# Placing VectorE's convolution taps, ScalarE's exponentials and TensorE's value units differently in a two-block transformer kernel on 8 cores

## The chip, the cores and the metric

One Trainium2 chip; the same program runs on 8 cores. Each core computes the first block in full (all 256 rows, or the 208 that it needs later) and of the second block its own 32 rows; no data passes between cores. The metric is the device time in microseconds of the slowest core. A core has TensorE (matmul, written PE; its weight loads are written PEld), VectorE (DVE), ScalarE (ACT), GpSimd (POOL) and SyncE (SP, which issues DMAs). Each engine takes its own instructions in order and waits on semaphores for the others.

## What is computed

Two blocks over x of 256 x 1024 in float32. The parts that the change touches:

```python
def conv_module(u, dw_w, dw_b, ln_g, ln_b, pw_w):
    a, gt = jnp.split(u, 2, axis=-1)
    v = a * jax.nn.sigmoid(gt)
    v = lax.conv_general_dilated(v, dw_w[:, None, :], ...) + dw_b   # depthwise, 31 taps
    v = jax.nn.silu(layer_norm(v, ln_g, ln_b))
    return v @ pw_w
def hybrid_mixer(h, ...):
    ... = jnp.split(h @ w_in, SPLIT_POINTS, axis=-1)
    conv_out = conv_module(u_conv, ...)
    nsa_out = nsa_attention(q, kc, vc, ks, vs, kw, vw, gates, ...)   # 16 heads, 3 branches
    y = sigmoid(g_conv) * conv_out + sigmoid(g_attn) * nsa_out
    return y @ w_out
def first_block(x, mem, ...):
    x = x + hybrid_mixer(rms_norm(x), ...)
    x = x + cross_attention(rms_norm(x), mem, ...)   # 4 heads
    x = x + swiglu(rms_norm(x), ...)
    return rms_norm(x)
def second_block(x, ...):
    a_out = spatial_gating(gelu(u_a), gelu(v_a), ...)      # layer norm of v_a, then mixing
    b_out = dilated_attention(q, k, v)                     # 8 heads
    x = x + concat(rms_norm(a_out), rms_norm(b_out)) @ w_out
    x = x + peer(rms_norm(x), ...)    # 8 heads x 16 experts a token, rows gathered
    return rms_norm(x)
```

## The kernel before

**Weights.** All weights of both blocks come as a stream of 128 x 1024 "units" through a ring of four slots. SyncE loads a unit (L1041); ScalarE rounds it to a high part (`hi`, L1219), VectorE subtracts to get the rest (`lo`, L1673: the "residual"), and TensorE multiplies three times with the parts. A unit's slot is free for rounding again when the unit four places before it has been used. `hi_to(n)` and `lo_to(n)` bring ScalarE and VectorE up to unit n - 1. Since every engine's list is in order, where a `hi_to` or `lo_to` stands sets what it waits behind. The units in order: 6 for keys of the memory, 16 `uconv` (even: value, odd: gate of a channel block), 2 `kc`, 2 `vc`, 8 `q`, 2 `ks`, 2 `kw`, 1 `gates`, 4 `v`, 16 `gattn`/`gconv`, 2 `xkb` (keys), 4 `xv` (values), 16 `pwout` (8 pointwise units, 8 of the output), then the rest.

**Convolution.** ScalarE takes the sigmoid of a gate unit (L1308), VectorE multiplies (`glu`, L1735), which frees TensorE's bank. Of the 31 taps of the 8 channel blocks ScalarE does the first (`first_tap`, L1300) and VectorE the other 30: 240 instructions at L1746, each adding onto the block's accumulator, so that a tap waits for the one before it of the same block. `some_taps(n)` issues the next n. Before, blocks were taken two at a time, alternating. `some_taps` stands at many places in VectorE's list; how many taps go where is written by hand.

**Attention loop.** For 8 pairs of heads TensorE does the transpositions of the even head (L623), the scores of the next pair (L611), half a gate unit (L413 to L415), the transpositions of the odd head, the other half, the values (L640) and the next gate unit; all gate units use one PSUM bank, which `gate_copy` (L1372, ScalarE) frees. VectorE adds the bias and takes the maximum (`nsa_bias`, L1771), ScalarE takes the exponentials (`nsa_exp`, L1351), VectorE scales (`nsa_scale`, L1792) and weighs (`nsa_weigh`, L1802), and ScalarE copies the transposed weights out (L1380).

**Behind the loop.** VectorE ends the taps, and adds the last two channel blocks to the channel sum (L1844, L1845; the first six are added by GpSimd, L1137 to L1142). TensorE averages it over channels (L691), VectorE subtracts the mean (L1851) and squares (L1855), TensorE averages the squares (L696), ScalarE takes the root, VectorE the reciprocal (L1692) and the normalizing product (L1861), ScalarE the SiLU (L1415) and the rounding (L1421), VectorE the residual of the operand (L1866) for the first pointwise unit. GpSimd multiplies attention by its gate, one instruction of 128 x 2048 (L1147). `mixed_chunk` and `mixed_rest` (L1875 to L1881) then make the operand of the output units.

**Second block.** TensorE's list around the change: value units 0 and 1, the scores (L914), wait for the layer norm `va_normed` (VectorE, L2105), the spatial mixing (L923), value unit 2, transposition of the mixed rows (L928), value unit 3, transposition of the probabilities (L934), output projection (L946), attention values (L967). In the end expert rows are gathered by 64 indirect DMAs of GpSimd (L1208) into 16 slots, with VectorE's dots (L2233), ScalarE's GELU (L1640), coefficients (L2239, L2240) and TensorE's sums (L1028).

## Time and profile before

| | us |
|---|---|
| median of 3 runs (774.35 to 778.29) | 774.83 |
| the profiled execution | 776.53 |
| its span on the slowest core (the others 756.3 to 769.6) | 774.6 |
| TensorE busy | 644.6 (83%) |
| VectorE busy | 564.3 (73%) |
| ScalarE busy | 376.3 (49%) |
| GpSimd busy | 146.7 (19%) |

A busy TensorE is not TensorE at its peak, since matmuls are pipelined and their ends are modelled. In the timelines a row gives the start, the length of the merged instructions, engine, line, operation, what is written and read, shapes, the count, and in brackets the idle time before it with what ended it. In a run of instructions the starts are closer together than the lengths say, as one overlaps the next.

### The profile page before, as it was taken

How to read it: one execution, taken by the hardware profiler on the slowest of the kernel's cores; microseconds unless marked ns; L12 is line 12 of the kernel's file. 1: busy time of each engine (PE TensorE's matmuls, PEld its weight loads, DVE VectorE, ACT ScalarE, POOL GpSimd, SP SyncE). 2: the span in 40 equal slices, each digit the busy share in tenths (PEclk: the TensorE clock that was granted, in tenths of full speed). 3: DMA queues.
4: the chain of work that ended last, by engine and by line, in shares of the span. 5: the costliest groups of instructions: out<-in, count | busy, mean ns of one | idle time of the engine just before them, and what ended most of it. 6: DMA issues, size and time to landing. Idle time of an engine off the chain costs nothing.

```text
span 774.6 us, 11991 instructions; the slowest of 8 cores (756.3 to 774.6 us)
## 1 busy us (share of the span) xinstructions
PE 644.6 (83%) x4468; PEld 542.1 (70%) x4468; DVE 564.3 (73%) x1273; ACT 376.3 (49%) x745; POOL 146.7 (19%) x175
## 2 busy tenths in 40 slices
PE   8899999988899679996999999999999985232424
PEld 7799999867777569985977898989887753100001
DVE  2569989799999997653755888877888845764332
ACT  3665544776867836445545655445456552200001
POOL 2110120010010220000110111110003214877740
PEclk9999999999999979996999999999999999555555
DMA  7766697344332426575444799999873856999992
GB/s 223 221 198 178 197 273 245 109 133 119 99 98 85 137 82 189 190 185 160 139 142 129 229 311 297 298 312 282 282 212 127 252 166 222 302 324 329 326 331 104
DMA packets 44586, 159.49 MB, mean 206 GB/s; under 512 B 5520, under 2 KB 6128, under 8 KB 44144
## 3 DMA queue, kind: packets, MB, share of 16 engines
q1 hardware_dynamic: 27168, 96.35, 40.6%
q0 software_dynamic: 17360, 62.37, 25.1%
q8 instruction: 36, 0.59, 0.3%
q14 instruction: 22, 0.18, 0.1%
HBM read 156.31 MB, written 1.21 MB: 203 GB/s over the span
## 4 chain that ended last, share of the span: by engine, by line
PE 53%; DVE 20%; DMA 11%; POOL 7%; ACT 4%; issue 4%; another core or an unknown queue 0%; SPq 0%; POOLq 0%; ACTq 0%; DVEq 0%
PE bank L420 11%; POOL arena L1208 7%; DVE arena L1746 6%; PE bank L413 5%; PE bank L414 5%; PE bank L415 5%; PE bank L422 5%; PE bank L706 4%; PE bank L707 4%; PE bank L708 4%; DVE ring_lo L1673 4%; DMA ring_raw<-in_stream 3%; DMA arena<-in_ev,arena 3%; DMA arena<-in_eu,arena 3%; DVE arena L1802 3%
## 5 line engine op out<-in xcount | busy, mean ns | idle before, releaser
L1673 DVE TENSOR_TENSOR ring_lo<-ring_raw,ring_hi 128x1024 fp32r<-128x1024 f32 x177 | 216.5, 1228 | 77.6 <-ACT ring_hi L1219 76.0
L1219 ACT ACTIVATE ring_hi<-ring_raw 128x1024 fp32r<-128x1024 f32 (+1 forms) x179 | 186.3, 1046 | 131.5 <-DMA ring_raw<-in_stream 41.3
L413 PE MATMUL bank<-operand_parts,ring_hi 128*128 128x256 f32 x488 | 142.4, 292 | 3.9 <-DVE ring_lo L1673 3.5
L414 PE MATMUL bank<-operand_parts,ring_hi 128*128 128x256 f32 x488 | 139.4, 286 | 0.0
L415 PE MATMUL bank<-operand_parts,ring_lo 128*128 128x256 f32 x488 | 139.2, 285 | 0.0
L420 PE MATMUL bank<-operand_parts,ring_hi 128*128 128x416 f32 x416 | 130.0, 375 | 0.6 <-DVE operand_parts L1915 0.6
L422 PE MATMUL bank<-operand_parts,ring_lo 128*128 128x208 f32 x416 | 107.9, 259 | 0.0
L413 PEld LDWEIGHTS bank<-operand_parts,ring_hi 128*128 128x128 f32 x488 | 95.0, 195 | 11.7 <-issue 8.2
L1746 DVE SCALAR_TENSOR_TENSOR arena<-arena 128x256 f32<-128x256 f32 x240 | 100.5, 477 | 3.0 <-ACT arena L1300 2.7
L1028 PE MATMUL bank<-arena 128*32 128x256 f32 x256 | 34.1, 633 | 73.5 <-DVE arena L2240 34.4
L414 PEld LDWEIGHTS bank<-operand_parts,ring_hi 128*128 128x128 f32 x488 | 95.1, 195 | 0.3
L415 PEld LDWEIGHTS bank<-operand_parts,ring_lo 128*128 128x128 f32 x488 | 95.0, 195 | 0.0
L420 PEld LDWEIGHTS bank<-operand_parts,ring_hi 128*128 128x128 f32 x416 | 79.7, 191 | 3.4 <-issue 1.0
L422 PEld LDWEIGHTS bank<-operand_parts,ring_lo 128*128 128x128 f32 x416 | 81.0, 195 | 0.9
L1028 PEld LDWEIGHTS bank<-arena 128*32 128x32 f32 x256 | 6.7, 141 | 100.8 <-DMA arena<-in_ev,arena 82.6
L2233 DVE CUSTOM_DVE_ANT_0 arena<-arena 128x1024 f32<-128x1024 f32 x32 | 39.2, 1227 | 47.2 <-issue 23.4
L706 PE MATMUL bank<-ring_hi,hidden_hi 128*128 128x512 f32 (+1 forms) x128 | 51.1, 400 | 0.2 <-DVE hidden_lo L2020 0.2
L707 PE MATMUL bank<-ring_lo,hidden_hi 128*128 128x512 f32 (+1 forms) x128 | 50.4, 394 | 0.0
L708 PE MATMUL bank<-ring_hi,hidden_lo 128*128 128x512 f32 (+1 forms) x128 | 50.2, 393 | 0.0
L1640 ACT ACTIVATE arena<-arena,second_stats 128x4 f32<-128x4 f32 x8 | 2.4, 298 | 84.2 <-DVE arena L2233 78.0
L1208 POOL DMA_INDIRECT arena<-in_ev,arena x32 | 38.1, 1192 | 13.1 <-issue 8.5
L1351 ACT ACTIVATE arena<-arena,row_max 128x128 f32<-128x128 f32 (+1 forms) x96 | 37.5, 394 | 0.8 <-DVE row_max L1771 0.6
(361 smaller groups left out, 1066.5 us busy)
## 6 DMA issues: line engine op xcount, KB each, us to landing
ring_raw<-in_stream SPq DMA_DIRECT2D x179, 512.0 KB, 4.8
arena<-in_late POOLq DMA_DIRECT2D x32, 512.0 KB, 7.5
arena<-bias_rows POOLq DMA_DIRECT2D x8, 384.0 KB, 4.2
arena<-in_memT SPq DMA_DIRECT2D x2, 512.0 KB, 7.7
arena<-in_xT POOLq DMA_DIRECT2D x1, 1024.0 KB, 7.5
arena<-in_xr POOLq DMA_DIRECT2D x1, 1024.0 KB, 14.7
arena<-in_w POOLq DMA_DIRECT2D x2, 512.0 KB, 18.5
arena<-in_memT POOLq DMA_DIRECT2D x1, 1024.0 KB, 6.6
```

The costliest lines, as they stand in the source:

```text
L413: pe.matmul(out, wh, xh, start=start, stop=False, **kw)
L414: pe.matmul(out, wh, xl, start=False, stop=False, **kw)
L415: return pe.matmul(out, wl, xh, start=False, stop=stop, **kw)
L420: pe.matmul(bank[b][:, 0:2 * N], w_hi[:, slot, c0], own_parts[:, c, :, :].rearrange("p a n -> p (a n)"), start=c == 0, stop=False, skip_gr ...
L422: return pe.matmul(bank[b][:, 0:N], w_lo[:, slot, c0], own_hi[:, c, :], start=False, stop=c == KC - 1, skip_group_check=True)
L706: pe.matmul(o, xh[:, t0], w_hi[:, slot, n0], start=start, stop=False, skip_group_check=True)
L707: pe.matmul(o, xh[:, t0], w_lo[:, slot, n0], start=False, stop=False, skip_group_check=True)
L708: return pe.matmul(o, xl[:, t0], w_hi[:, slot, n0], start=False, stop=stop, skip_group_check=True)
L1208: pool.indirect_dma_start(slots[:, g % SLOTS, :], None, eu_d if kind == "up" else ev_d, bass.IndirectOffsetOnAxis(ap=expert[:, n:n + 1], a ...
L1219: act.activation(w_hi[:, slot, 0:n], raw[:, slot, 0:n], ACT.Copy).then_inc(hi_ready, 1)
L1673: dve.tensor_tensor(w_lo[:, slot, 0:n], raw[:, slot, 0:n], (raw if n == 1 else w_hi)[:, slot, 0:n].bitcast(F32), ALU.subtract)\
L1746: dve.scalar_tensor_tensor(cacc[:, c, :], vconv[:, c, k:k + S], dw[:, c, k:k + 1], cacc[:, c, :], ALU.mult, ALU.add)\
```

## The change

Taps: the order becomes two interleaved streams, even blocks and odd blocks, the even one seven taps ahead; they begin two units sooner (at the first `glu`), six instead of four go beside four of the `q` units, 16 instead of 8 stand ahead of the attention loop, fewer in the loop, more behind it. ScalarE: `first_tap` of a block stands ahead of the next rounding, and the even head's exponentials ahead of the gate copy. VectorE in the loop: the second residual of a pair stands ahead of the odd head's scale. TensorE: the second key unit stands ahead of the channel sum, two of the four value units ahead of the variance; in the second block a value unit stands ahead of the spatial mixing. The squares of the convolution go from VectorE to ScalarE, the gating product from GpSimd to VectorE in eight pieces. At the end the coefficients of a batch follow its own dots. The core of the diff:

```diff
+        EARLY_TAPS = 7
+        STREAMS = [[(c, k) for c in range(odd, KC, 2) for k in range(1, CONV_W)] for odd in range(2)]
+        TAPS = STREAMS[0][:EARLY_TAPS]
+        for _a, _b in itertools.zip_longest(STREAMS[0][EARLY_TAPS:], STREAMS[1]):
+            TAPS += [_t for _t in (_a, _b) if _t]
...
             project_cols(U["xkb"], 0, ("xkb", 0), O_XV, parts=mem_parts)
+            project_cols(U["xkb"] + 1, 1, ("xkb", 1), parts=mem_parts)
             pe.wait_ge(csum_done, 1)
             drained(4)
             pe.matmul(bank[4][:, 0:S], ones[:], csum, start=True, stop=True).then_inc(conv_sum, 1)
-            project_cols(U["xkb"] + 1, 1, ("xkb", 1), parts=mem_parts)
+            for t in range(TT):
+                take(2 + t, ("xv0", t))
+            for j in range(2):
+                row_unit(U["xv"], j, 2, parts=mem_parts)
             take(5, "cvar")
...
-            for j in range(4):
+            for j in range(2, 4):
                 row_unit(U["xv"], j, 2, parts=mem_parts)
...
+            own_row_unit(U["v2"], 2, 4)
             pe.wait_ge(va_normed, 1)
...
-            own_row_unit(U["v2"], 2, 4)
+            own_row_unit(U["v2"], 3, 4)
             pe.wait_ge(mix_rows_ready, 1)
...
-            own_row_unit(U["v2"], 3, 4)
...
-            pool.wait_ge(gate_sig, 1)
-            emptied(pool, ("o", KC - 1))
-            pool.tensor_tensor(qT, qT, gatt, ALU.mult).then_inc(attention_gated, 1)
...
             for j in range(KC):
+                hi_to(U["uconv"] + 2 * j + RING)
+                if j:
+                    emptied(act, ("uconv", 2 * (j - 1)))
+                    first_tap(j - 1)
                 from_unit(U["uconv"] + 2 * j + 1)
...
-                if j:
-                    emptied(act, ("uconv", 2 * (j - 1)))
-                    first_tap(j - 1)
...
+                else:
+                    nsa_exp(2 * pair + 2)
                 gate_copy(2 * pair + 1, 7 if pair + 1 < NH // 2 else LAST_GATE)
                 if pair + 1 < NH // 2:
-                    nsa_exp(2 * pair + 2)
                     nsa_exp(2 * pair + 3)
...
+            for c in range(KC):
+                act.wait_ge(conv_cent, c + 1)
+                act.activation(hf[:, c, :], cacc[:, c, :], ACT.Square).then_inc(conv_sq, 1)
             sqrt_ahead()
...
-            branch_squares(0, 1)
             act.wait_ge(unit_done, U["v2"] + 4)
...
             ins.then_inc(bank_free[3], 1)
+            branch_squares(0, 1)
...
-                if u >= U["uconv"] + 4:
-                    some_taps(3 if u < U["kc"] and j % 2 == 0 else 4)
+                if u >= U["uconv"] + 2:
+                    some_taps(3 if u < U["kc"] and j % 2 == 0 else 6 if U["q"] + 2 <= u < U["q"] + 6 else 4)
...
-            some_taps(8)
+            some_taps(16)
...
                     nsa_bias(2 * pair + 2)
-                    some_taps(3)
                     nsa_bias(2 * pair + 3)
-                lo_to(U["gattn"] + 2 * pair + 1 + RING)
...
+                    lo_to(U["gattn"] + 2 * pair + 1 + RING)
+                    some_taps(2)
                     nsa_scale(2 * pair + 2)
                     nsa_weigh(2 * pair + 2)
...
+                    some_taps(2)
+                    lo_to(U["gattn"] + 2 * pair + 2 + RING)
                     nsa_scale(2 * pair + 3)
                     nsa_weigh(2 * pair + 3)
-                    lo_to(U["gattn"] + 2 * pair + 2 + RING)
-                some_taps(5 if pair < 4 else 4)
+                    some_taps(5 if pair < 4 else 4)
+                else:
+                    lo_to(U["gattn"] + 2 * pair + 1 + RING)
+                    some_taps(9)
+                    operand_rest(O_XV, lambda c: mem2[:, c, :])
+                    some_taps(9)
...
-                    dve.tensor_tensor(hf[:, c - 1, :], cacc[:, c - 1, :], cacc[:, c - 1, :], ALU.mult).then_inc(conv_sq, 1)
...
             def mixed_chunk(j):
                 lo_to(pwout_unit(0, j) + RING)
+                dve.tensor_tensor(qT[:, j, :], qT[:, j, :], gatt[:, j, :], ALU.mult).then_inc(attention_gated, 1)
                 dve.wait_ge(unit_done, pwout_unit(0, j) + 1)
...
-            up_dots(0)
-            up_dots(1)
-            coefficients(0)
+            for b in range(2):
+                up_dots(b)
+                coefficients(b)
...
                 up_dots(b)
-                coefficients(b - 1)
-            coefficients(PICKS // BATCH - 1)
+                coefficients(b)
```

## Rows read from the trace of the kernel before

**Rows 1.** Windows: stretch, us; busy (count) PE PEld DVE ACT POOL; clock, DMA, GB/s.
```profile
80.00:90.00 10.00, 10.00 (x86) 10.00 (x85) 9.93 (x20) 5.25 (x8) 0.00 (x0) 1.00 0.62 188
...
209.00:223.00 14.00, 11.80 (x93) 9.89 (x92) 13.86 (x57) 8.90 (x30) 2.41 (x3) 0.88 0.36 103
...
264.00:276.00 12.00, 0.33 (x4) 0.13 (x2) 11.86 (x21) 5.18 (x5) 8.89 (x1) 0.72 0.00 0
...
305.00:338.00 33.00, 33.00 (x203) 29.70 (x202) 21.12 (x30) 13.99 (x19) 0.00 (x0) 1.00 0.62 201
...
700.00:720.00 20.00, 6.39 (x48) 1.24 (x48) 8.13 (x16) 0.60 (x2) 13.90 (x14) 0.50 1.00 330
```
**Rows 2.** Timeline of VectorE ahead of the attention loop.
```profile
56.26 0.88 DVE L1746 SCALAR_TENSOR_TENSOR arena<-arena 128x256 f32<-128x256 f32 x2 [2.73 <-ACT arena L1300]
...
66.41 0.41 DVE L1735 TENSOR_TENSOR arena<-bank,act_out 128x256 f32<-128x256 f32 x1
...
71.91 0.41 DVE L1735 TENSOR_TENSOR arena<-bank,act_out 128x256 f32<-128x256 f32 x1
...
115.79 1.22 DVE L1673 TENSOR_TENSOR ring_lo<-ring_raw,ring_hi 128x1024 fp32r<-128x1024 f32 x1 [2.20 <-ACT ring_hi L1219]
...
143.81 0.29 DVE L1771 CUSTOM_DVE_ANT_0 arena<-bank,arena 128x128 f32<-128x128 f32 x1 [3.55 <-PE bank L611]
```
**Rows 3.** Timeline of ScalarE in the convolution's projections.
```profile
61.39 0.59 ACT L1300 ACTIVATE arena<-arena 128x256 f32<-128x256 f32 x1
61.88 1.05 ACT L1219 ACTIVATE ring_hi<-ring_raw 128x1024 fp32r<-128x1024 f32 x1
```
**Rows 4.** Chain of waits in the loop: start, length, engine, line.
```profile
195.51 1.14 DVE ring_lo L1673
...
209.23 1.14 DVE ring_lo L1673
```
**Rows 5.** Timeline of VectorE and ScalarE in one pair of the loop.
```profile
206.66 1.27 DVE L1746 SCALAR_TENSOR_TENSOR arena<-arena 128x256 f32<-128x256 f32 x3
...
206.83 0.41 ACT L1351 ACTIVATE arena<-arena,row_max 128x128 f32<-128x128 f32 x1 [0.32 <-DVE row_max L1771]
...
209.32 0.40 ACT L1351 ACTIVATE arena<-arena,row_max 128x128 f32<-128x128 f32 x1
...
211.68 1.04 ACT L1219 ACTIVATE ring_hi<-ring_raw 128x1024 fp32r<-128x1024 f32 x1
...
211.89 1.29 DVE L1802 TENSOR_SCALAR arena<-arena,row_scale 128x128 f32<-128x128 f32 x6
```
**Rows 6.** Timeline of TensorE: first transposition of two pairs.
```profile
199.52 0.55 PE L623 MATMUL bank<-ident,arena 128*128 128x128 f32 x3 [0.63 <-DVE arena L1802]
...
213.23 0.44 PE L623 MATMUL bank<-ident,arena 128*128 128x128 f32 x2 [2.20 <-DVE arena L1802]
```
**Rows 7.** Timeline of VectorE and GpSimd at the channel sum.
```profile
263.19 7.60 DVE L1746 SCALAR_TENSOR_TENSOR arena<-arena 128x256 f32<-128x256 f32 x19
...
266.26 8.89 POOL L1147 TENSOR_TENSOR arena<-arena 128x2048 f32<-128x2048 f32 x1 [14.66 <-ACT arena L1404]
...
270.90 4.53 DVE L1844 TENSOR_TENSOR arena<-arena 128x256 f32<-128x256 f32 x1
275.46 0.42 DVE L1845 TENSOR_TENSOR arena<-arena 128x256 f32<-128x256 f32 x1
```
**Rows 8.** Timeline of TensorE and VectorE from variance to the convolution's operand.
```profile
280.98 3.62 PE L696 MATMUL bank<-arena,ones_mean 128*128 128x256 f32 x16
...
285.21 1.75 DVE L1692 RECIPROCAL std<-std 128x256 f32<-128x256 f32 x1 [0.32 <-ACT std L1412]
...
292.95 2.76 DVE L1866 TENSOR_TENSOR operand_parts<-arena,operand_parts 128x256 fp32r<-128x256 f32 x8
```
**Rows 9.** Timeline of TensorE in the second block: mixing, attention values.
```profile
626.00 0.43 PE L923 MATMUL bank<-arena 128*32 128x64 f32 x16 [2.79 <-DVE arena L2105]
...
634.50 1.15 PE L967 MATMUL bank<-arena 128*64 128x32 f32 x32
```

More of the change, by code:

```diff
@@ L12 @@
 from contextlib import ExitStack
+import itertools
 import math
@@ L350, in build, with taps_until @@
         (O_MEM, O_MIX, O_XV, O_CONV, O_Y, O_X, O_XO, O_FFN, O_2) = range(9)
-        VECTOR_TAPS = KC * (CONV_W - 1)
+        EARLY_TAPS = 7
[3 more added lines that the diff above has]
+            TAPS += [_t for _t in (_a, _b) if _t]
+        def taps_until(c, k):
+            return TAPS.index((c, k)) + 1
         LAST_GATE = 1
@@ L697, in _ @@
             m.then_inc(conv_var, 1)
-            for t in range(TT):
-                take(2 + t, ("xv0", t))
-            for j in range(4):
+            for j in range(2, 4):
                 row_unit(U["xv"], j, 2, parts=mem_parts)
@@ L1134, in _ @@
                     if hh == after_head:
-                        pool.wait_ge(taps, 2 * (CONV_W - 1) * (pair + 1))
+                        pool.wait_ge(taps, taps_until(2 * pair, CONV_W - 1))
+                        pool.wait_ge(taps, taps_until(2 * pair + 1, CONV_W - 1))
                         if pair == 0:
@@ L1739, in tap @@
             def tap(n):
-                pair, k, c = n // (2 * (CONV_W - 1)), n // 2 % (CONV_W - 1) + 1, n % 2
-                c += 2 * pair
+                c, k = TAPS[n]
                 if k == 1:
@@ L1744, in tap @@
                 else:
-                    dve.wait_ge(taps, n - 1)
+                    dve.wait_ge(taps, taps_until(c, k - 1))
                 dve.scalar_tensor_tensor(cacc[:, c, :], vconv[:, c, k:k + S], dw[:, c, k:k + 1], cacc[:, c, :], ALU.mult, ALU.add)\
@@ L1751, in some_taps @@
             def some_taps(count):
-                for n in range(tapped[0], min(tapped[0] + count, VECTOR_TAPS)):
+                for n in range(tapped[0], min(tapped[0] + count, len(TAPS))):
                     tap(n)
-                tapped[0] = min(tapped[0] + count, VECTOR_TAPS)
+                tapped[0] = min(tapped[0] + count, len(TAPS))
             for u in range(U["uconv"], U["gates"]):
@@ L1824, in _ @@
                     nsa_bias(2 * pair + 2)
-                    some_taps(3)
                     nsa_bias(2 * pair + 3)
-                lo_to(U["gattn"] + 2 * pair + 1 + RING)
-                if pair + 1 == NH // 2:
-                    operand_rest(O_XV, lambda c: mem2[:, c, :])
-                some_taps(3)
-                if pair + 1 < NH // 2:
+                    lo_to(U["gattn"] + 2 * pair + 1 + RING)
+                    some_taps(2)
                     nsa_scale(2 * pair + 2)
                     nsa_weigh(2 * pair + 2)
-                some_taps(3)
-                if pair + 1 < NH // 2:
+                    some_taps(2)
+                    lo_to(U["gattn"] + 2 * pair + 2 + RING)
                     nsa_scale(2 * pair + 3)
                     nsa_weigh(2 * pair + 3)
-                    lo_to(U["gattn"] + 2 * pair + 2 + RING)
-                some_taps(5 if pair < 4 else 4)
-            some_taps(VECTOR_TAPS)
+                    some_taps(5 if pair < 4 else 4)
[4 more added lines that the diff above has]
+                    some_taps(9)
+            some_taps(len(TAPS))
             dve.wait_ge(csum_seq, 5)
-            dve.wait_ge(taps, VECTOR_TAPS)
+            dve.wait_ge(taps, len(TAPS))
             after(dve.tensor_tensor(csum, csum, cacc[:, KC - 2, :], ALU.add))
@@ L1847, in _ @@
             dve.wait_ge(conv_sum, 1)
-            dve.wait_ge(taps, VECTOR_TAPS)
-            for c in range(KC + 1):
-                if c < KC:
-                    dve.tensor_tensor(cacc[:, c, :], cacc[:, c, :], bank[4][:, 0:S], ALU.subtract).then_inc(conv_cent, 1)
-                if c:
-                    dve.wait_ge(conv_cent, c)
-                    dve.tensor_tensor(hf[:, c - 1, :], cacc[:, c - 1, :], cacc[:, c - 1, :], ALU.mult).then_inc(conv_sq, 1)
+            dve.wait_ge(taps, len(TAPS))
+            for c in range(KC):
+                dve.tensor_tensor(cacc[:, c, :], cacc[:, c, :], bank[4][:, 0:S], ALU.subtract).then_inc(conv_cent, 1)
             lo_to(U["xkb"] + 1 + RING)
@@ L1870, in mixed_chunk @@
                 lo_to(pwout_unit(0, j) + RING)
+                dve.tensor_tensor(qT[:, j, :], qT[:, j, :], gatt[:, j, :], ALU.mult).then_inc(attention_gated, 1)
                 dve.wait_ge(unit_done, pwout_unit(0, j) + 1)
-                dve.wait_ge(gate_sig, 2)
-                dve.wait_ge(attention_gated, 1)
                 b, _ = filled[("pw", j)]
@@ L1876, in mixed_chunk @@
                 emptied(dve, ("pw", j))
+                dve.wait_ge(attention_gated, j + 1)
                 dve.tensor_tensor(hf[:, j, :], cacc[:, j, :], qT[:, j, :], ALU.add).then_inc(y_ready, 1)
@@ L1881, in mixed_rest @@
                 dve.tensor_tensor(h_lo[:, j % 2, :], hf[:, j, :], h_hi[:, j % 2, :].bitcast(F32), ALU.subtract).then_inc(y_split, 1)
+            dve.wait_ge(gate_sig, 2)
+            emptied(dve, ("o", KC - 1))
             mixed_chunk(0)
```

## Prediction

> **What bounds the kernel now.** I read the windows first, then each engine's timeline in the stretches that the change touches, and the chain of waits for the order. Four stretches matter. (a) In the convolution's projections (60 to 130 us) TensorE is busy without a gap: 86 matmuls in 10 us [rows 1], so two units of 24 take 48/86 of 10 = 5.6 us. VectorE goes beside it at nearly the same pace: one gated product to the next takes 71.91 - 66.41 = 5.50 us [rows 2]. (b) In the attention loop VectorE is the bound: it is busy 13.86 of 14 us from 209 to 223 [rows 1], a pair of heads takes 209.23 - 195.51 = 13.72 us [rows 4], and TensorE waits at the first transposition of each pair, 2.20 us in one, 0.63 in the next [rows 6]. (c) From 264 to 276 us TensorE stands still, 0.33 us busy of 12 [rows 1], until VectorE has done the last taps and the sum over channels; behind that TensorE is full again to 338 us (33.00 of 33 from 305 on [rows 1]). (d) In the second block it waits 2.79 us for the layer norm of the gating values [rows 9]. The last 110 us are gathers at 330 GB/s with the DMA engines full [rows 1]; they start earlier or later with the rest and take as long as before, and the new order of dots and coefficients there I cost at 0: what hides it is that a batch's "down" rows land after the next batch's "up" rows anyway.
>
> **Counting the taps.** A tap costs 0.395 us in a run (19 in 7.60 [rows 7]). Up to the attention loop the old schedule does 42 + 64 + 8 + 12 = 126 of the 240; the new one 49 + 72 + 16 + 12 = 149. A pair had 14 (the first four) or 13 and has 9 or 8. Behind the last residual of the loop stood 19, now 31. So 23 taps (9.1 us) leave the path from the loop to the channel sum.
>
> **Part 1, taps ahead of the loop.** The 23 fall on idle places: 2.73 us at 56.26, and a place of 1.7 ahead of it; 2.20 at 115.79 (the longest of four, 4.3 in all); 3.55 at 143.81 [rows 2]. That is 12.3 us for 9.1, so the place suffices. The first seven taps belong to one channel block and each waits for the one before: I take 0.48 + 0.03 = 0.51 us apiece, the tap's length (0.48, from 3 in 1.27 [rows 5]) and the 0.03 at which a dependent VectorE instruction follows (270.90 + 4.53 to 275.46 [rows 7]); they still end in time for the gated product that frees TensorE's bank. But ScalarE's order changes too: the first tap of block j (0.59 us) now stands ahead of the rounding of the next weight unit (1.05 us) [rows 3], and it waits for the gated product. From the end of that product to the next rounded unit it is thus 1.65 us, where VectorE has three taps to do, 1.19. VectorE idles 0.46 per block, its pace goes from 5.50 to 5.96, over TensorE's 5.6, and TensorE waits for the bank: 0.35 x 5 blocks less 0.2 of slack = **+1.5 us**. Bounds: -0.3 (ScalarE's earlier rounding hides it) to +3.6 (six times 0.46, and 0.8 for the serial taps).
>
> **Part 2, the loop up to the channel sum.** Removed: 23 taps, **-9.1**. The two streams are seven apart, so the last seven taps are serial again: 7 x (0.51 - 0.395) = **+0.8**. New wait: the second residual of a pair now stands ahead of the odd head's weighing, and it needs a rounding that ScalarE does behind both heads' exponentials. These take 2.49 us a head (206.83 to 209.32), the rounding 1.04 [rows 5]. From the end of the even head's bias: 2.49 + a gate copy of 0.3 + 2.49 + 1.0 = 6.3 us. VectorE gets there after 1.30 (the other head's bias, 207.93 to the residual at 209.23 [rows 4, 5]), 1.14 (residual [rows 4]), 0.8 (two taps), 1.6 (scale and weighing, 1.29 of it [rows 5]) and 0.8 = 5.6. So it waits about 0.64 us in six of the seven pairs (the first has one residual more): **+3.8**; bounds 0 and 3.8, since the ScalarE work is all in rows. Behind that wait are queued the odd weighing, five taps and the next pair's bias, so it counts in full. A pair then takes 13.7 - 2.0 + 0.64 = 12.4 us; TensorE's own work in one is 213.23 - 199.52 - 2.20 = 11.5 [rows 6], so VectorE and ScalarE together stay the bound. The exponentials moved forward delay the copy that frees the gate bank by some 2.5 us; TensorE waits 0.7 us there, inside its 0.9 of slack. GpSimd's product: the first addition of the channel sum takes 4.53 us where its twin takes 0.42, and ends 0.3 us after GpSimd's 8.89 us product [rows 7]. Without the product: **-4.1**.
>
> The 18 taps beside that product kept their 0.395 us [rows 7], so the two engines don't simply slow each other: one of them stands still. The Trainium skill (SBUF — State Buffer, section "Who interferes with whom") says that a VectorE instruction with two inputs in SBUF and a GpSimd instruction that reads SBUF exclude each other, and whichever starts first keeps the port to its end. By that rule the trace agrees: taps without a gap kept GpSimd out until 270.8, then GpSimd kept VectorE out; the 4.1 is the same by rule and row. It also speaks against what stays on GpSimd: the channel additions there can hold up a weighing, and the third now waits for tap 187 and not 180. An eighth of the product's length bounds one at 8.89/8 = 1.1 us (an estimate); the 0.64 us wait covers most of it, and I take 0.
>
> Sum at the channel sum: +1.5 - 9.1 + 0.8 + 3.8 - 4.1 = **-7.1 us**.
>
> **Part 3, the statistics.** Before, behind the channel sum, TensorE did a key unit (slow, the clock having fallen: 0.72 in 264 to 276 [rows 1]), the variance (3.6 us, to 284.60 [rows 8]) and four value units (10.9), and only then needed the convolution's operand: the first pointwise unit began 19.45 us after the sum. Now the key unit goes into the idle time ahead of the sum; behind it come two value units (5.5, and 1.8 for the low clock: to 7.5), the variance to 11.0, two value units to 16.4. The chain from the variance to the first operand residual is unchanged: 284.6 to 292.95 + 0.41 = 8.8 us, with the reciprocal's 1.75 in it [rows 8]. So the operand is there at 11.0 + 8.8 = 19.8: the 10.9 us that covered the chain have become 5.5, and the gain of the key unit is spent on a wait of 3.4 us. The squares move from VectorE to ScalarE, which is idle then, and end at about 4.4: hidden by the value units. Behind the operand residuals stand three weight residuals and the first mixed chunks, now with a 0.42 us product each in place of GpSimd's; the first output rows start some 1.4 us later than TensorE could. Together **+1.7 us** (0.3 + 1.4); bounds 0 (the shorter idle leaves the clock up) to +3.2 (it falls again in the 3.4 us). Later chunks hide the product in VectorE's waits: TensorE is 100% busy there [rows 1].
>
> **Part 4, second block.** The third value unit (3.0 us) moves ahead of the wait for the layer norm: the 2.79 us [rows 9] are filled, the mixing follows 0.1 us later than before, and the two units end at 629.4 instead of 632.1. ScalarE takes the value rows first and the gated rows' squares behind them; what is late next, the turned probabilities, is ready by 631.2. The second attention product (634.50 [rows 9]) starts 2.4 us sooner: **-2.4**; bounds -1.0 and -2.8.
>
> **Sum.** -7.1 + 1.7 - 2.4 = -7.8 us. The profiled execution took 776.53 us (span 774.6): 768.7. Against the median of the runs, 774.83: **767.0 us**.
>
> **Rivals.** *No new wait*: ScalarE runs ahead, the 0.64 us don't arise, the loop goes at 11.8 us a pair, just over TensorE's 11.5: 763.2 us. For it: ScalarE is half idle; against: the exponentials can't start before the bias. *The idle places aren't free* (the taps are only moved): VectorE feeds a TensorE that is full in stretch (a), with 0.1 us of slack per block; if each added tap delays a unit, the 9.1 us come back and the sum is -7.8 + 9.1 - 1.5 = -0.2: 774.6 us. Against it: the idle rows [rows 2]. *TensorE's clock*: with less VectorE work TensorE gets two short waits a pair (gate bank and transposition) instead of one. In 209 to 223 us the mean granted clock was 0.88 [rows 1], so 3.4 us of 14 at 1.2 GHz, and TensorE had waited 2.20 us just then [rows 6]; that costs 1.7 us of work. Two falls a pair make 11.5 + 3.4 + 0.7 = 15.6 us against 13.7, x 7 = +13; with part 1 (+1.5), the 12 taps more behind the loop and the product gone (+4.7 + 0.8 - 4.1), parts 3 and 4, +15.4: 790 us, slower. It decides once a pair of TensorE's takes over 13.7 us. Against it: after the wait of 0.63 us the clock stayed up, and the waits I expect are like that one. The Trainium skill (TensorE: Matmul & The Clock Gate, Part 1) has the clock held down by default and released by activity; no row here shows what waits of 0.7 us twice a pair do.
>
> **How the numbers follow.** Forecast 0.62, no new wait 0.12, places not free 0.17, clock 0.09. The forecast's terms at their bounds give -15 to -3; the range 761.5 to 772.0 takes in the first rival and leaves out the other two but for their near side. About 0.5% (3.9 us) is what a measurement of this kernel can tell from no change. Faster by more: 0.62 + 0.12 = 0.74; within it 0.17; slower 0.09.
>
> **What would show it.** VectorE's gated products 5.9 to 6.0 us apart, with idle before a residual there; attention pairs 12.4 us apart with about 0.6 us of idle before each pair's second residual, released by ScalarE's rounding; no VectorE addition over 0.5 us at the channel sum; TensorE waiting some 7 us for that sum and 3 to 4 us at the first pointwise unit; no wait before the spatial mixing. The prediction is wrong if pairs stay over 13 us, if the operand chain is not what the pointwise unit waits for, or if the loop starts more than 3 us late.

## The result and the profile after

The changed kernel takes 766.47 us (median of 4 runs, 763.49 to 769.66), the kernel before 774.59 us in the runs beside it: a ratio of 0.9875, 95% interval 0.984 to 0.991. That is 8.1 us less; forecast were 767.0 us and 7.8 less. The total hit, but no part did so exactly, as the stretches show: part 1 came out 0.5 us lower than forecast, part 2 0.8 lower, part 3 1.0 higher and part 4 0.7 higher. That these nearly cancel is luck.

The table cuts each core's trace at the first instruction of a step and gives the median over the cores. The marks are the first sigmoid of the convolution's projections, the first bias of the attention loop, the matmul of the channel sum, the end of the variance's matmuls, the first output addition behind the pointwise units, the first scores of the second block's values, and its second attention product. In some executions two neighbouring cores show a granted clock of about 0.87 and take longer: the medians leave such cores out, and a ratio in which all executions of a kernel had such a pair says little.

| stretch, us | before | after | difference | forecast |
|---|---|---|---|---|
| sigmoid to first bias (part 1) | 99.60 | 100.56 | +0.96 | +1.5 |
| first bias to channel sum (part 2) | 132.17 | 122.78 | -9.39 | -8.6 |
| channel sum to output additions (part 3) | 62.74 | 65.44 | +2.70 | +1.7 |
| of it, channel sum to variance | 8.89 | 11.89 | +3.00 | |
| additions to second block's scores | 281.31 | 279.98 | -1.33 | 0 |
| scores to second attention product (part 4) | 11.37 | 9.64 | -1.73 | -2.4 |
| second attention product to the end | 134.54 | 135.35 | +0.81 | 0 |

The last row and the one from the additions to the second block's scores change from one execution to the next by about as much: three traces of the changed kernel give 135.35, 136.32 and 135.97, and 279.98, 281.66 and 279.84. I read nothing from them.

Windows of the kernel after, slowest core: start:end, us, busy (count) of PE, PEld, DVE, ACT, POOL, then clock, DMA share, GB/s.

```profile
57.00:90.00 33.00, 33.00 (x272) 32.54 (x271) 31.21 (x58) 15.98 (x24) 0.00 (x0) 1.00 0.58 177
190.00:202.00 12.00, 11.03 (x100) 9.53 (x99) 11.37 (x52) 9.78 (x33) 0.72 (x1) 1.00 0.36 108
262.00:269.00 7.00, 1.64 (x12) 1.44 (x11) 6.61 (x15) 1.33 (x2) 0.00 (x0) 0.85 0.00 0
269.00:277.00 8.00, 8.00 (x26) 6.33 (x26) 5.68 (x11) 4.22 (x10) 0.00 (x0) 0.70 0.48 142
...
281.00:290.00 9.00, 5.54 (x26) 4.36 (x25) 7.12 (x13) 7.87 (x19) 0.00 (x0) 1.00 0.00 0
290.00:300.00 10.00, 10.00 (x72) 9.99 (x71) 9.86 (x18) 7.08 (x11) 0.00 (x0) 0.83 0.66 218
```

Against [rows 1], VectorE's load in the projections falls from 9.93 of 10 us to 31.21 of 33, the loop's stretch has the full clock, and where TensorE stood still for nearly all of 12 us ahead of the channel sum it waits 5.36 (the timeline below). New is a hole behind the variance, 5.54 busy of 9.

Waits of TensorE in the whole kernel after (who waits, for whom, us in total, times, longest):

```profile
PE bank L421 <- ACT arena L1379: 6.6, 7, 1.8
PE bank L700 <- DVE arena L1855: 5.4, 1, 5.4
...
PE bank L421 <- DVE operand_parts L1871: 3.5, 1, 3.5
...
PE bank L631 <- DVE arena L1812: 1.4, 2, 0.8
```

The first row is the gate bank, seven waits; the transposition, which waited in both pairs of [rows 6], waits twice in the whole loop.

VectorE's timeline in the projections, in one pair of heads and at the channel sum (start, length, engine, line, operation, tiles, shapes, count, idle before):

```profile
61.43 0.42 DVE L1746 TENSOR_TENSOR arena<-bank,act_out 128x256 f32<-128x256 f32 x1
61.89 1.28 DVE L1756 SCALAR_TENSOR_TENSOR arena<-arena 128x256 f32<-128x256 f32 x3
63.48 1.22 DVE L1684 TENSOR_TENSOR ring_lo<-ring_raw,ring_hi 128x1024 fp32r<-128x1024 f32 x1 [0.31 <-ACT ring_hi L1225]
...
67.34 0.42 DVE L1746 TENSOR_TENSOR arena<-bank,act_out 128x256 f32<-128x256 f32 x1
...
189.97 0.28 DVE L1781 CUSTOM_DVE_ANT_0 arena<-bank,arena 128x128 f32<-128x128 f32 x1
...
197.48 1.23 DVE L1684 TENSOR_TENSOR ring_lo<-ring_raw,ring_hi 128x1024 fp32r<-128x1024 f32 x1 [0.49 <-ACT ring_hi L1225]
...
202.29 0.28 DVE L1781 CUSTOM_DVE_ANT_0 arena<-bank,arena 128x128 f32<-128x128 f32 x1
...
257.88 9.66 DVE L1756 SCALAR_TENSOR_TENSOR arena<-arena 128x256 f32<-128x256 f32 x22
267.65 0.42 DVE L1854 TENSOR_TENSOR arena<-arena 128x256 f32<-128x256 f32 x1
268.11 0.42 DVE L1855 TENSOR_TENSOR arena<-arena 128x256 f32<-128x256 f32 x1
```

Gated products stand 5.91 us apart (5.50 in [rows 2]) with 0.31 idle before a residual; a pair takes 202.29 - 189.97 = 12.32 us (13.72 in [rows 4]) with 0.49 idle behind ScalarE's rounding; both additions of the channel sum take 0.42, where [rows 7] have 4.53 and 0.42.

TensorE's timeline from the channel sum to the first pointwise unit, and in the second block:

```profile
268.59 1.22 PE L700 MATMUL bank<-arena,ones_mean 128*128 128x256 f32 x2 [5.36 <-DVE arena L1855]
269.25 0.99 PE L509 MATMUL bank<-ring_hi,memory_parts 128*128 128x512 f32 x1
270.04 0.63 PE L510 MATMUL bank<-ring_lo,memory_parts 128*128 128x512 f32 x1
...
276.84 0.39 PE L511 MATMUL bank<-ring_hi,memory_parts 128*128 128x512 f32 x1
277.07 3.61 PE L708 MATMUL bank<-arena,ones_mean 128*128 128x256 f32 x16
...
289.60 0.36 PE L421 MATMUL bank<-operand_parts,ring_hi 128*128 128x256 f32 x1 [3.46 <-DVE operand_parts L1871]
...
618.42 0.43 PE L934 MATMUL bank<-arena 128*32 128x64 f32 x16
...
624.24 1.14 PE L977 MATMUL bank<-arena 128*64 128x32 f32 x32
```

The value units begin at 0.63 us a matmul and end at 0.39, since the wait before them lowered the clock; the pointwise unit waits 3.46 us, where before it had no wait. The spatial mixing (618.42) waits for nothing, against 2.79 us in [rows 9].

### The profile page after: what moved, and what is told of

It reads as the page before. It is cut to its first block, busy times and chain, and to the rows that moved or that the text cites. A ratio compares the mean times of both kernels' runs of the same rounds, so it can differ in the third digit from the quotient of the medians.

```text
span 761.5 us, 11999 instructions; the slowest of 8 cores (753.5 to 761.5 us)
## 1 busy us (share of the span) xinstructions
PE 641.7 (84%) x4468; PEld 538.9 (71%) x4468; DVE 562.0 (74%) x1273; ACT 378.5 (50%) x753; POOL 138.1 (18%) x174
## 4 chain that ended last, share of the span: by engine, by line
PE 54%; DVE 17%; DMA 11%; POOL 7%; ACT 7%; issue 4%; SPq 0%; POOLq 0%; ACTq 0%; DVEq 0%
PE bank L428 11%; POOL arena L1214 7%; DMA arena<-in_ev,arena 6%; DVE arena L1756 5%; PE bank L430 5%; PE bank L716 4%; PE bank L717 4%; PE bank L718 4%; DVE ring_lo L1684 4%; PE bank L421 4%; PE bank L422 4%; PE bank L423 4%; DMA ring_raw<-in_stream 4%; ACT arena L1358 3%; DVE arena L1812 2%
## 5 line engine op out<-in xcount | busy, mean ns | idle before, releaser
L1214 POOL DMA_INDIRECT arena<-in_ev,arena x32 | 36.2, 1131 | 9.8 <-issue 7.0
```

What stands on the lines that cost most here:

```text
L1214: pool.indirect_dma_start(slots[:, g % SLOTS, :], None, eu_d if kind == "up" else ev_d, bass.IndirectOffsetOnAxis(ap=expert[:, n:n + 1], a ...
```

## Theory, rivals, and the experiments

The theory is the forecast's: the product on GpSimd was worth 4.1 us, the taps off the path 9.1 less 0.8, six new waits behind ScalarE's rounding cost 3.8, the taps ahead of the loop 1.5 by ScalarE's order, the statistics 1.7. Its rivals are that the places for the taps aren't free, that another engine bounds a pair once VectorE is relieved, and that the loss at the statistics comes from the order of the units themselves. Four kernels take one part alone or back, three mend one suspected loss each, two combine these. In all of them the whole computation is done.

**The product alone.** The kernel before, with the product on VectorE.

```diff
-            pool.tensor_tensor(qT, qT, gatt, ALU.mult).then_inc(attention_gated, 1)
...
+                dve.tensor_tensor(qT[:, j, :], qT[:, j, :], gatt[:, j, :], ALU.mult).then_inc(attention_gated, 1)
```

> The kernel before with one part of the change alone: the two gating products of a block go from GpSimd (a single 512-column instruction) to VectorE, in the mixing loop, one chunk of 128 columns each. By the forecast the block of GpSimd between the last taps and the channel sum goes, and the channel sum, the squares and all behind them come 4.1 us sooner: 774.6 to 770.5, a ratio of 0.995. If instead the last tap's accumulation ends as late as the product did, the product hid beside it and the time stays at 774.6 (ratio 1.000). If VectorE's four products hold up the attention's tail more than GpSimd's one did, it is over 775.

(The product is one instruction of 128 x 2048 in the kernel before and eight of 128 x 256 here, not the sizes and counts that the expectation names.)

Measured: ratio 0.993 (0.9883 to 0.9977). The stretch from the first bias to the channel sum went from 132.17 to 128.10 us, -4.07, and the statistics did not move with it (62.58). VectorE at the channel sum in this kernel:

```profile
260.55 7.61 DVE L1743 SCALAR_TENSOR_TENSOR arena<-arena 128x256 f32<-128x256 f32 x19
268.26 0.42 DVE L1841 TENSOR_TENSOR arena<-arena 128x256 f32<-128x256 f32 x1
268.72 0.43 DVE L1842 TENSOR_TENSOR arena<-arena 128x256 f32<-128x256 f32 x1
```

The same 19 taps as in [rows 7] take as long, and the addition of 4.53 us takes 0.42. So that addition was held up by GpSimd's product, and the term of -4.1 is shown.

**The second block alone.** The kernel before, with one value unit ahead of the mixing; ScalarE's squares of the gated rows go behind its copies of the value rows and the probabilities, too.

```diff
+            own_row_unit(U["v2"], 2, 4)
...
-            own_row_unit(U["v2"], 2, 4)
+            own_row_unit(U["v2"], 3, 4)
...
-            own_row_unit(U["v2"], 3, 4)
```

> The kernel before with the second block's edits alone: one value unit goes ahead of the mixing and the squares' branch stands behind it. By the forecast the wait of 2.79 us ahead of the mixing goes and the time falls by 2.4 (1.0 to 2.8): a ratio of 0.997. After the change the medians of the eight cores showed 1.7 us between the second block's scores and its attention values; if that is the part's own worth, the ratio is 0.998, and the stretch ahead of the second block doesn't move. If the gain came from elsewhere (the statistics' order, the product on VectorE in the second block), the stretch from scores to attention values stays at 11.4 us.

Measured: ratio 0.9963 (0.9911 to 1.0014), which alone can't be told from no change. The stretch from scores to attention product is 9.63 to 9.71 us in every core, as after the whole change, and the stretches ahead of it that are steady enough to tell did not move (99.59, 132.19 and 62.88): the part's worth is this stretch's. In the kernel before it was 10.3 to 15.2 us, another length in each core. In the core from which I took the 2.79 us it was 12.20, so 2.56 went there; another, with 10.51 us, waited only 1.09 for the mixing. TensorE before, on that other core:

```profile
619.60 0.43 PE L923 MATMUL bank<-arena 128*32 128x64 f32 x16 [1.09 <-DVE arena L2105]
```

The median gained 1.73. What of it reaches the time depends on which core comes last.

**The taps back.** The changed kernel with the numbers of taps at each place as before.

```diff
-                if u >= U["uconv"] + 2:
-                    some_taps(3 if u < U["kc"] and j % 2 == 0 else 6 if U["q"] + 2 <= u < U["q"] + 6 else 4)
+                if u >= U["uconv"] + 4:
+                    some_taps(3 if u < U["kc"] and j % 2 == 0 else 4)
...
-            some_taps(16)
+            some_taps(8)
...
-                    some_taps(2)
+                    some_taps(5)
...
-                    some_taps(2)
+                    some_taps(4)
```

> The changed kernel with the number of taps at each place as before: none in two of the glu units, four instead of six at the q projections, eight instead of sixteen at the scores, and five, four and five in a pair of heads. The rest of the change stays. By the forecast the 23 taps taken off the path are worth 9.1 us of a pair loop's length, less 1.5 us ahead of the loop and 0.8 for serial taps: this kernel is some 7 us slower than the changed one, 766.5 to 773 (ratio to the kernel before 0.998). Its pair takes 13.7 us instead of 12.3, and the glu units 5.5 us instead of 5.9. If the pair were bound by TensorE or ScalarE rather than by VectorE's taps, the pair stays at 12.3 to 12.6 us and the kernel is at most 2 us slower or even faster by the 1 us that the taps cost ahead of the loop.

Measured: ratio 0.9944 (0.989 to 0.9998). The pair is back at 13.71 us, and the stretch from bias to channel sum at 129.26: the taps are worth 129.26 - 122.78 = 6.48 us there, the new waits included, which short taps bring with them. Ahead of the loop it takes 98.97 us instead of 100.56, so they cost 1.6 there. A pair bound by TensorE or ScalarE is refuted: it follows the number of taps. The serial taps at the end are here as well, since the order of the two streams stays; of the last ten, seven wait for the one before:

```profile
262.97 4.92 DVE L1756 SCALAR_TENSOR_TENSOR arena<-arena 128x256 f32<-128x256 f32 x10
```

Unforeseen is the stretch from channel sum to variance, 9.64 us instead of 11.89, with the same order of the units. TensorE in this kernel:

```profile
268.94 0.70 PE L700 MATMUL bank<-arena,ones_mean 128*128 128x256 f32 x2 [2.09 <-DVE arena L1855]
269.28 0.58 PE L509 MATMUL bank<-ring_hi,memory_parts 128*128 128x512 f32 x1
269.70 0.39 PE L510 MATMUL bank<-ring_lo,memory_parts 128*128 128x512 f32 x1
```

With more taps in the loop fewer stand behind it, TensorE waits 2.09 instead of 5.36 us for the sum, and on this core the value units run at 0.39 us a matmul from the second on. So part of the loss at the statistics is the clock after the wait. Over the three stretches this kernel is 2.7 us longer than the changed one (291.4 against 288.8), where some 7 was expected: 1.6 of the 6.5 come back ahead of the loop and 2.2 at the statistics. The intervals of the two ratios overlap and don't tell 2.7 from 7.

**The statistics' order back.** The changed kernel with TensorE's order there as before.

```diff
-            project_cols(U["xkb"] + 1, 1, ("xkb", 1), parts=mem_parts)
             pe.wait_ge(csum_done, 1)
...
-            for j in range(2):
-                row_unit(U["xv"], j, 2, parts=mem_parts)
+            project_cols(U["xkb"] + 1, 1, ("xkb", 1), parts=mem_parts)
             take(5, "cvar")
...
-            for j in range(2, 4):
+            for j in range(4):
                 row_unit(U["xv"], j, 2, parts=mem_parts)
```

> The changed kernel with TensorE's order around the convolution statistics as before: the second half of the memory keys behind the channel sum, and all four value units behind the variance. The forecast put the change's order there at a loss of 1.7 us (the operand is ready 19.8 us after the sum and TensorE waits 3.4 us at the first pointwise unit), and the medians of the cores showed 2.7. If the order itself costs that, this kernel is 1.7 to 2.7 us faster than the changed one: 766.5 to about 764 (ratio to the kernel before 0.985 to 0.986). If the loss belongs to VectorE and ScalarE (the product is on VectorE now, the squares are split), undoing TensorE's order gives nothing back and it stays at 766.5; if two value units really fill the wait for the variance, it is slower by up to their time on TensorE beside that wait, about 769.

Measured: ratio 0.9874 (0.9827 to 0.9921), the changed kernel's. From channel sum to additions it takes 66.78 us, 1.3 more than the changed kernel and 4.0 more than the kernel before. TensorE at the channel sum and the variance, and ScalarE there:

```profile
267.51 1.22 PE L699 MATMUL bank<-arena,ones_mean 128*128 128x256 f32 x2 [8.23 <-DVE arena L1853]
...
275.03 5.38 PE L704 MATMUL bank<-arena,ones_mean 128*128 128x256 f32 x16 [1.87 <-ACT arena L1418]
...
274.21 0.37 ACT L1242 ACTIVATE arena<-bank 128x256 f32<-128x256 f32 x1
274.48 2.54 ACT L1418 ACTIVATE arena<-arena 128x256 f32<-128x256 f32 x8
```

The variance now waits 1.87 us for the squares, which the change moved to ScalarE, and runs at the low clock, 5.38 us instead of 3.61. But this kernel doesn't test the order by itself. In ScalarE's list the squares (L1418) stand behind the copy of the second key unit (L1242), and TensorE makes that unit behind the sum again: the squares end 9.5 us after the sum (277.02 - 267.51), where the changed kernel has them after 4.4. Undoing the order alone gives nothing back, and the number of value units stays open. The next kernel keeps the key unit ahead of the sum and changes that number alone.

**One value unit ahead of the variance.**

```diff
-            for j in range(2):
+            for j in range(1):
                 row_unit(U["xv"], j, 2, parts=mem_parts)
...
-            for j in range(2, 4):
+            for j in range(1, 4):
                 row_unit(U["xv"], j, 2, parts=mem_parts)
```

> The changed kernel with one value unit instead of two between the channel sum and the variance, and three instead of two behind it. The operand's path (variance, root, reciprocal, product, residual) is to start one unit sooner if the variance's matmul is held up by the value units on TensorE, and TensorE's wait of 3.46 us at the first pointwise unit shrinks by up to one unit's time: a gain of 1.5 to 2.9 us (ratio to the kernel before 0.984 to 0.9855). If the squares on ScalarE and VectorE end last, not the value units, the operand is ready at the same time, and only TensorE's wait ahead of the variance grows as that behind it shrinks: no change, 0.9875.

Measured: 761.59 us, ratio 0.9805 (0.9705 to 0.9906). Channel sum to additions takes 62.25 us, 3.2 less than the changed kernel and half a microsecond less than the kernel before; the other stretches stay. TensorE:

```profile
271.42 1.22 PE L700 MATMUL bank<-arena,ones_mean 128*128 128x256 f32 x2 [6.84 <-DVE arena L1855]
272.08 0.99 PE L509 MATMUL bank<-ring_hi,memory_parts 128*128 128x512 f32 x1
...
277.49 3.62 PE L708 MATMUL bank<-arena,ones_mean 128*128 128x256 f32 x16
...
290.02 0.36 PE L421 MATMUL bank<-operand_parts,ring_hi 128*128 128x256 f32 x1 [0.73 <-DVE operand_parts L1871]
```

The variance's matmuls begin 6.07 us after the sum instead of 8.48, the operand comes that much sooner, and three units cover its chain but for 0.73 us. Behind that short wait the clock holds: 1.00 from 290 to 300 us here, 0.83 in the changed kernel's same window. Two units were one too many.

**The pair's residual back behind the weighing.**

```diff
-                    lo_to(U["gattn"] + 2 * pair + 2 + RING)
                     nsa_scale(2 * pair + 3)
                     nsa_weigh(2 * pair + 3)
+                    lo_to(U["gattn"] + 2 * pair + 2 + RING)
```

The changed kernel itself ran again beside this one, as a measure.

> The changed kernel once more, as the measure for the runs beside it on this chip: ratio to the kernel before 0.9875 as measured first; stretches between the stage marks as in its first trace, to a few tenths of a microsecond in the medians of the cores.

> The changed kernel with one line moved: in a pair of heads VectorE makes the second residual behind the odd head's weighing again, not ahead of it. The wait of 0.49 us ahead of that residual (behind ScalarE's rounding) is to be gone. If VectorE bounds the pair throughout, six pairs give back 6 x 0.49, 2.9 us (ratio to the kernel before 0.984, the pair 11.8 instead of 12.3). If the residual is wanted by TensorE's next unit as soon as it is there, the wait only changes its place to TensorE and the gate, and the pair stays at 12.3 us: no change (0.9875), or slower if the weighing ahead of it makes TensorE wait longer than 0.49.

Measured: a ratio of 0.9981 (0.9935 to 1.0027), one of those that say little; the repeats of the changed kernel, beside this one (median 775.30 us) and once more later (777.03), give no ratio for the same reason. The stretches tell it apart: bias to channel sum 120.92 us, against 122.46 in the repeat. One pair of heads in this kernel, VectorE's timeline on one of the six cores of that median, and behind it the window of the same stretch, columns as above:

```profile
199.97 0.28 DVE L1781 CUSTOM_DVE_ANT_0 arena<-bank,arena 128x128 f32<-128x128 f32 x1
...
208.58 1.21 DVE L1684 TENSOR_TENSOR ring_lo<-ring_raw,ring_hi 128x1024 fp32r<-128x1024 f32 x1
...
211.70 0.28 DVE L1781 CUSTOM_DVE_ANT_0 arena<-bank,arena 128x128 f32<-128x128 f32 x1
```

```profile
200.00:212.00 12.00, 11.46 (x103) 9.93 (x102) 11.86 (x55) 9.65 (x33) 0.72 (x1) 1.00 0.44 124
```

The wait is gone and the pair takes 11.73 us instead of 12.32. That is 0.58 for each of three pairs on this core and as much for the last; but TensorE is busy 11.46 of 12 us, and on three of the six cores one pair takes 12.8 to 13.0 us, with TensorE's clock lower ahead of it. On those the last five pairs gain 0.9 to 1.1 us, on the others 2.3. The window of the first slow pair on such a core:

```profile
182.00:188.00 6.00, 6.00 (x43) 5.37 (x43) 5.93 (x21) 4.00 (x10) 0.72 (x1) 0.76 0.57 137
```

TensorE has no gap there and a granted clock of 0.76, behind a wait of 2.75 us for the gate copy; VectorE's next bias then waits 0.9 us for it. On the other two such cores the six microseconds around the end of this wait (176 to 182) show 0.72; on the three without a slow pair the clock stays at 1.00, behind a wait of the same length. So the theory's waits count in full only while TensorE's clock is up: with the pair at 11.73, little above its 11.46, TensorE is the next bound.

**ScalarE's rounding first.**

```diff
-                hi_to(U["uconv"] + 2 * j + RING)
+                hi_to(U["uconv"] + 2 * j + RING + (1 if j > 1 else 0))
                 if j:
                     emptied(act, ("uconv", 2 * (j - 1)))
                     first_tap(j - 1)
```

> The changed kernel with ScalarE's order in the convolution's glu units changed: from the third unit on, the rounding of the ring buffer that VectorE's residual waits for goes one unit earlier, ahead of the first tap that now stands before it. By the forecast the glu units lengthened from 5.50 to 5.96 us (5.90 measured) because VectorE has its taps there and waits 0.31 for the rounding: if the wait is the cause, the pace falls to 5.5 to 5.6 us and the kernel gains 1 to 1.8 us (ratio 0.985 to 0.986). If the taps themselves fill VectorE, the pace stays at 5.9 and the time at 0.9875.

Measured: ratio 0.9849 (0.9744 to 0.9953); sigmoid to first bias 99.28 us, where the changed kernel's three traces have 100.56 to 101.20, and the kernel before 99.60. VectorE in the projections of this kernel:

```profile
69.66 0.42 DVE L1746 TENSOR_TENSOR arena<-bank,act_out 128x256 f32<-128x256 f32 x1
71.30 1.22 DVE L1684 TENSOR_TENSOR ring_lo<-ring_raw,ring_hi 128x1024 fp32r<-128x1024 f32 x1
...
75.16 0.41 DVE L1746 TENSOR_TENSOR arena<-bank,act_out 128x256 f32<-128x256 f32 x1
```

All the taps are still there, the idle before the residual is gone, and the products are again 5.50 us apart. So the places were free but for some 0.3 us (98.97 with the taps back), and what the change paid ahead of the loop was the order of two instructions on ScalarE. A part of the gain goes back in the next stretch, 123.10 us against 122.78: the two together take 222.4 instead of 223.3.

**The three mended together, and two of them.** All three edits above, and without the pair's residual. The changed kernel ran beside them a third time; it is the later repeat named above.

> The changed kernel with three edits together: the pair's second residual behind the odd head's weighing, ScalarE's rounding one unit earlier in the glu units, and one value unit instead of two ahead of the variance. Alone, and in cores with an undisturbed clock, the stretches that they touch moved by -1.8, -1.2 and -3.2 us against the changed kernel. If they stand apart from each other, the sum is -6.2: 766.5 to about 760, a ratio to the kernel before of 0.980 to 0.982. If the earlier channel sum meets the same memory attention on TensorE, part of it goes into a longer wait ahead of the channel sum, the clock falls lower there, and it is -4 to -5 (0.983).

> The changed kernel with two of these edits, the value unit and the rounding, and the pair as in the changed kernel. By the sum of the stretches -4.4 us: 766.5 to about 762, a ratio to the kernel before of 0.982 to 0.984. What the kernel with all three has below this is the worth of the pair's residual order: 1.8 us if the wait of 0.49 bounds the pair, nothing if another engine takes its place.

> The changed kernel once more beside these two, for the direct comparison on one chip: ratio to the kernel before 0.9875 as measured first (0.984 to 0.991).

Measured: 758.44 us with all three, ratio 0.9802 (0.977 to 0.9834); 760.89 us with two, ratio 0.9843 (0.9793 to 0.9893). The stretches of the first are 99.27, 122.08 and 61.47 us: together 282.8, against 288.8 in the changed kernel and 294.5 in the kernel before. This version is faster than both; the pair's residual adds 1.0 us in the loop and 0.7 at the statistics over the version with two, though the intervals of these two ratios overlap.

## Why the prediction was right or wrong, point by point

**Part 1: the cause right, the size a little off.** The step that was mis-sized is the +1.5. It was put down to VectorE idling 0.46 us per block behind ScalarE's first tap and rounding; it idles 0.31 and the pace is 5.91, not 5.96. The whole stretch rose by 0.96. The taps alone cost 1.6 there, as forecast; left out was that the rest of the change takes 0.6 off it (98.97 with the taps back, against 99.60 before). The rival "places aren't free" is refuted by the run with the rounding first: 99.28 us with all the taps.

**Part 2: the total close, one term too large, one put at nothing.** The product: -4.1 forecast, -4.07 shown alone. The waits: the step that failed is "six waits of 0.64, counted in full, +3.8". There are five of 0.49, 2.45 in all, and taking them away gives 1.5 to 1.9 back, the difference to the changed kernel's traces. The taps: the run with the taps back has its last seven taps serial like the changed kernel, so its -6.48 stands against -9.1 alone, and -9.1 + 2.45 = -6.65 is near it. The serial taps: 22 taps take 9.66 us; less the last one's 0.48 that is 9.18 for 21 distances, 8.30 at 0.395 each, so +0.88 where 0.8 was forecast.

Product, taps and waits make -4.07 - 6.48 = -10.55, and -9.39 was measured. The 1.16 between is what the kernel with the taps back has above the kernel with the product alone (129.26 against 128.10). Of it 0.88 are the serial taps (4.92 us for ten gives the same figure). The rest is a term that the forecast put at 0, since the wait would cover it: GpSimd's last two channel additions hold up a weighing. VectorE's weighing in two successive pairs of the changed kernel, and GpSimd beside the second:

```profile
211.35 1.36 DVE L1812 TENSOR_SCALAR arena<-arena,row_scale 128x128 f32<-128x128 f32 x6
...
219.55 2.11 DVE L1812 TENSOR_SCALAR arena<-arena,row_scale 128x128 f32<-128x128 f32 x6
...
219.36 0.73 POOL L1151 TENSOR_TENSOR arena<-arena 128x256 f32<-128x256 f32 x1 [7.02 <-DVE arena L1756]
220.17 0.87 POOL L1153 TENSOR_TENSOR arena<-arena 128x256 f32<-128x256 f32 x1
```

The second weighing takes 0.75 us longer, and VectorE then comes too late to wait for the rounding: this is the pair without the sixth wait. It takes 12.17 us (214.60 to 226.77); the next one, with as many taps and with the wait, takes 11.84. So the additions cost 0.33 + 0.49 = 0.82. In the kernel before they cost one pair 0.48 (205.36 to 219.56 is 14.20, and the pair ahead of it took 13.72). The difference of 0.34 and the 0.88 make 1.22 for the 1.16. The kernel with the taps back pays as much for them, since its fifth pair, with one tap fewer than the fourth's 13.72, takes 14.14.

**Part 3: the mechanism right, one number too small.** The wait of 3.4 us at the pointwise unit came out at 3.46, but its end came later: 21.0 us after the sum, where 19.8 was forecast. The step that failed is "two value units (5.5, and 1.8 for the low clock: to 7.5), the variance to 11.0": they ended 8.64 us after the sum and the variance at 12.09. The clock stayed low for more of the units than I had taken, 1.1 us more, and the pointwise units behind the 3.46 us paid once more (0.83 in 290 to 300). I had put the second of these in the bound of +3.2, and 2.70 lies within it. What I didn't ask was whether one unit would do: the squares end 273.03 - 268.59 = 4.4 us after the sum, as forecast, and a second unit hides nothing.

The squares' end, ScalarE in the changed kernel:

```profile
270.30 2.73 ACT L1420 ACTIVATE arena<-arena 128x256 f32<-128x256 f32 x8 [5.65 <-DVE arena L1860]
```

**Part 4: the size of one core.** -2.4 was read from the slowest core; that core gained 2.56 and the median of the cores 1.73. The step that failed is taking one core's wait for the kernel's.

**The rivals.** "No new wait" is refuted by the 0.49 us rows. The clock rival is refuted for this kernel: the gate bank's waits (6.6 us in seven) left the granted clock at 1.00 in every window of 12 us from 178 to 238; and the loop never got the second wait that the rival needs, as the transposition's went. Its mechanism shows elsewhere: in the kernel with the residual behind the weighing the gate bank's wait grew to 2.75 us, and on three of six cores the clock fell behind it. The product's 4.1 us came from the row, and the product alone gives 4.07. The Trainium skill (SBUF — State Buffer, section "Who interferes with whom") lets a VectorE instruction with two inputs in SBUF and a GpSimd instruction that reads SBUF exclude each other; that run agrees with it. The new order of coefficients at the end was costed at 0 and not tried by itself: its cost stays open, as the stretch to the end varies by over a microsecond between executions.

## What to carry to other kernels

Work moved off the bounding engine is worth its length, less the waits it exposes: list what the relieved engine meets next, in the order of the other engine's queue, since here the rounding behind two heads' exponentials and behind a first tap took back some 2 us that reordering two lines returned (sigmoid to channel sum 223.3 us in the changed kernel, 221.4 with all three edits). And the neighbouring stretches answer: the 23 taps were worth 6.5 us in the loop and 2.7 over all three. Filling a wait with independent work pays only up to the moment the awaited operand is ready; a unit more delays the chain and empties the place that it would have covered later. And a wait read from the slowest core is that core's: look at the same row in the others before it goes into a sum.

## What the runs showed of the hardware

The length of a wait doesn't settle by itself whether TensorE's clock falls. In the kernel with the taps back, the same 2.09 us ahead of the channel sum left the 24 value matmuls behind it 0.236 us from start to start on one core (the mean of 23 distances), and 0.305 on another. With the residual behind the weighing, a wait of 2.75 us for the gate copy left the clock at 1.00 on three cores and brought it to 0.72 to 0.76 over six microseconds on three others. In the changed kernel waits of 0.5 to 1.8 us left the loop at the full clock, while behind the 5.36 us ahead of the sum the first value matmuls, at 1.2 GHz, took 0.63 us instead of 0.39. And a single instruction of VectorE beside GpSimd's product took some eleven times its length, 4.53 us against 0.42, while the 19 before it were not slowed; six instructions of a weighing took 2.11 instead of 1.36 us beside two additions of GpSimd.
